# A mixture of experts whose tokens are fetched by an indirect DMA instead of one-hot matmuls, and whose expert outputs are stored and combined once at the end

### What is the reference?

```python
xn = rms_norm(x, g_norm)
logits = (xn @ w_router).astype(jnp.float32)
top_v, top_i = lax.top_k(logits, TOP_K)          # TOP_K = 2 of 8
top_w = jax.nn.softmax(top_v, axis=-1)
gate = jnp.sum(jax.nn.one_hot(top_i, N_EXPERTS) * top_w[..., None], axis=-2)
for e in range(N_EXPERTS):                       # D_FF_EXPERT = 3584
    he = jax.nn.silu(xn @ w_gate[e]) * (xn @ w_up[e])
    y = y + gate[..., e:e + 1] * (he @ w_down[e])
```

### What was edited?

**Tokens.** The normed tokens `xtk` are stored once to a DRAM buffer `xs` by POOL. For each item PE's `slots()` multiplies the one-hot matrix by a column of token numbers (three float32 products one column wide), DVE turns the result into row numbers `idx` (`slot_tokens`), and POOL fetches the 128 rows with one indirect DMA into `xgt` (`fetch_tokens`). PE's `tokens(half)` transposes them, four 128x128 blocks for each half, where the gathers stood. The one-hot matrix with the gates (`Pg`), `gates()`, `ptp` and `combine` are gone.

**Outputs.** Banks 4 and 5 are copied, unsplit, to `ybuf` (one half on ACT, one on DVE), which POOL stores to rows of a DRAM buffer `ys` (128 rows for each item). After the loop, six indirect DMAs fetch the two rows of each token into `expert_out` (`outrow` holds the row numbers), and DVE multiplies by the gate and adds to `acc`. Rows of `ys` of the four possible extra items are filled early in the kernel.

**Tables.** The steps that choose the extra items are done for all four at once; the gates and `outrow` are worked out behind the first `take_tokens`.

```diff
-            def gather(half):
-
+            def slots():
+                for t0, tn, tt in TOK:
+                    ins = pe.matmul(bank[7][:, 0:1], Pm[0:tn, tt, :], mc("tok")[0:tn, tt:tt + 1], start=(tt == 0), stop=(tt == 2))
+                ins.then_inc(S["misc_full"], 1)
+
+            def tokens(half):
                 for q in range(4):
                     m = half * 4 + q
-                    for t0, tn, tt in TOK:
-                        ins = pe.matmul(bank[6 + half][:, q * P:(q + 1) * P], xtk[0:tn, tt, m * P:(m + 1) * P],
-                                        Pm[0:tn, tt, :], start=(tt == 0), stop=(tt == 2))
+                    ins = pe.transpose(bank[6 + half][:, q * P:(q + 1) * P], xgt[:, m * P:(m + 1) * P], ident)
                 ins.then_inc(S["misc_full"], 1)
...
                 gate(0, lambda: pe.wait_ge(S["xg_ready"], it + 1))
-                pe.wait_ge(S["y_free"], it + 1)
-                combine(it, 0)
-                up(0, lambda: combine(it, 1))
-                combine(it, 2)
+                up(0)
                 for j in range(CE - 1):
-                    gate(j + 1, gates if j == 0 else None)
+                    gate(j + 1)
                     turn(j)
                     up(j + 1)
+                    if j == 0:
+                        pe.wait_ge(S["p_made"], it + 2)
+                        free(it, 1)
+                        slots()
+                        pe.wait_ge(S["y_free"], it + 1)
                     down(j)
                 turn(CE - 1)
-                pe.wait_ge(S["p_made"], it + 2)
-                free(it, 14)
-                gather(0)
+                pe.wait_ge(S["xgt_full"], it * 16 + 32)
+                free(it, SHARED - 2)
+                tokens(0)
                 down(CE - 1)
-                free(it, 15)
-                gather(1)
-            pe.wait_ge(S["y_free"], n_items + 1)
-            for tile in range(3):
-                combine(n_items, tile)
+                free(it, SHARED - 1)
+                tokens(1)
...
+            def slot_tokens(full):
+                v.wait_ge(S["misc_full"], full)
+                v.tensor_scalar(idx[:, :], bank[7][:, 0:1], float(T - 1), None, ALU.min).then_inc(S["idx_made"], 1)
+                v.memset(cols[0:1, 15:16], 0.0).then_inc(S["misc_free"], 1)
...
-                        low(yp[:, 1, 0:CW], bank[4][:, :], yp[:, 0, 0:CW])
-                        low(yp[:, 1, CW:D], bank[5][:, :], yp[:, 0, CW:D]).then_inc(S["y_free"], 1)
+                        v.tensor_copy(ybuf[:, CW:D], bank[5][:, :]).then_inc(S["y_free"], 1)
...
+            for t0, tn, tt in TOK:
+                v.wait_ge(out_full[tt], 32)
+                for k in range(2):
+                    ins = v.scalar_tensor_tensor(out=acc[0:tn, tt, :], in0=expert_out[0:tn, k, tt, :], scalar=gk[0:tn, tt, k:k + 1],
+                                                 in1=acc[0:tn, tt, :], op0=ALU.mult, op1=ALU.add)
...
+            def fetch_tokens(count):
+                g.wait_ge(S["xs_stored"], 48)
+                g.wait_ge(S["idx_made"], count)
+                g.indirect_dma_start(xgt, None, xs[:, :], bass.IndirectOffsetOnAxis(ap=idx[:, 0:1], axis=0)).then_inc(S["xgt_full"], 16)
...
+            with g.Fori(2, n_items + 2) as it:
+                fetch_tokens(it)
+                g.wait_ge(S["y_free"], it)
+                g.dma_start(ys[bass.ds(it * P - 2 * P, P), :], ybuf[:, :]).then_inc(S["y_stored"], 16)
+            g.wait_ge(S["y_stored"], n_items * 16 + 16 * EXTRA)
...
+            for t0, tn, tt in TOK:
+                for k in range(2):
+                    g.indirect_dma_start(expert_out[0:tn, k, tt, :], None, ys[:, :],
+                                         bass.IndirectOffsetOnAxis(ap=outrow[0:tn, k, tt:tt + 1], axis=0)).then_inc(out_full[tt], 16)
```

More of the change, by code:

```diff
@@ L133, in build @@
             pass
-        sb("below", [P, ARENA - 4 * D - 4 * CW - 2 * T])
-        yp = sb("yp", [P, 2, D], F32R)
-        ptp = sb("ptp", [P, 2, T], F32R)
+        sb("below", [P, ARENA - 3 * D - 4 * CW])
+        ybuf = sb("ybuf", [P, D])
         xgp = sb("xgp", [P, 2, D], F32R)
@@ L234, in build, with table @@
         hh = [area(7168, CW), area(7680, CW)]
-        Pm, Pg = area(10240, 3, P), area(10624, 3, P)
+        Pm = area(10240, 3, P)
+        xgt = area(3072, D)
+        xs = nc.dram_tensor("xs", [T, D], F32, kind="Internal").ap()
+        ys = nc.dram_tensor("ys", [ITEMS * P, D], F32, kind="Internal").ap()
+        expert_out = mring[:, 3:6, :].rearrange("p h n -> p (h n)").rearrange("p (k t n) -> p k t n", k=2, t=3)
         gfin = area(9216, D)
         sl = [area(6144, CW), area(6656, CW)]
[L238 to L248, removed]
+        rt = area(8192, 544)
+        taken = [0]
+        def table(*dims):
+            n = math.prod(dims)
+            v = rt[:, taken[0]:taken[0] + n]
+            taken[0] += n
+            return v.rearrange("p (a b) -> p a b", a=dims[0]) if len(dims) == 2 else v
+        lg, mk, pos, oh1, oh2, top, idf = (table(3, E) for _ in range(7))
+        gk, cnt, fl, cum, nf, posI = table(3, 2), table(E), table(2 * E), table(2 * E), table(8), table(3, ITEMS + 1)
+        sel, part16 = table(EXTRA, 2 * E), table(EXTRA, 2 * E)
+        kb, pos2, rB, row, rsel = table(EXTRA), table(3, 2 * E), table(E), table(3, E), table(3, E)
+        rowf = table(2, 3)
+        wide48 = area(6144, 3, EXTRA, 2 * E)
+        idx = sb("idx", [P, 1], U32)
+        outrow = sb("outrow", [P, 2, 3], U32)
         idu = sb("idu", [P, 3, 8], U32)
@@ L268, in build @@
         half_full = [sem(f"half_full{k}") for k in range(HALVES)]
+        out_full = [sem(f"out_full{tt}") for tt in range(3)]
         w_in, w_out = i["w_in_a"][0], i["w_out_a"][0]
@@ L355, in wview, with shared_at, freed_at, turn_use @@
             return home(name)[:, 0:k * n].rearrange("p (c n) -> p c n", c=k)
-        SHARED = 6 + 1 + CE + 2
+        SHARED = CE + 1 + 2
+        def shared_at(it, use):
+            return it * SHARED + 3 + use + 1
+        def freed_at(it, use):
+            return it * (SHARED - 1) + 2 + use + 1
+        def turn_use(j):
+            return j if j == 0 else j + 1
         def place(h):
@@ L907, in free @@
                 else:
[L908 to L917, removed]
+                    pe.wait_ge(S["misc_free"], freed_at(it, use - 2 + (use == 0)))
             with pe.Fori(0, n_items) as it:
@@ L959, in down @@
                         ins.then_inc(S["used"], 1)
[L961 to L968, removed]
+                pe.wait_ge(S["misc_free"], freed_at(it, -1))
                 gate(0, lambda: pe.wait_ge(S["xg_ready"], it + 1))
-                pe.wait_ge(S["y_free"], it + 1)
-                combine(it, 0)
-                up(0, lambda: combine(it, 1))
-                combine(it, 2)
+                up(0)
                 for j in range(CE - 1):
-                    gate(j + 1, gates if j == 0 else None)
+                    gate(j + 1)
                     turn(j)
                     up(j + 1)
+                    if j == 0:
+                        pe.wait_ge(S["p_made"], it + 2)
+                        free(it, 1)
+                        slots()
+                        pe.wait_ge(S["y_free"], it + 1)
                     down(j)
                 turn(CE - 1)
-                pe.wait_ge(S["p_made"], it + 2)
-                free(it, 14)
-                gather(0)
+                pe.wait_ge(S["xgt_full"], it * 16 + 32)
+                free(it, SHARED - 2)
+                tokens(0)
                 down(CE - 1)
-                free(it, 15)
-                gather(1)
-            pe.wait_ge(S["y_free"], n_items + 1)
-            for tile in range(3):
-                combine(n_items, tile)
+                free(it, SHARED - 1)
+                tokens(1)
         @block.vector
@@ L1415, in _ @@
             link(v.tensor_tensor(cum, cum, fl, ALU.subtract))
[L1416 to L1427, removed]
-            v.tensor_copy(ints[0:1, 0:2 + EXTRA], nf[0:1, 0:2 + EXTRA]).then_inc(S["tables_ready"], 1)
+            extras = lambda a: a.unsqueeze(1).to_broadcast([P, EXTRA, 2 * E])
+            link(v.tensor_tensor(sel, extras(cum), mc("jidx").rearrange("p (j x) -> p j x", j=EXTRA), ALU.is_equal))
+            link(v.tensor_tensor(sel, sel, extras(fl), ALU.mult))
+            link(v.tensor_tensor(part16, sel, extras(mc("eidx")), ALU.mult))
+            link(v.reduce_sum(nf[:, 1:1 + EXTRA], part16, AX.X))
+            v.tensor_copy(ints[0:1, 0:2 + EXTRA], nf[0:1, 0:2 + EXTRA]).then_inc(S["tables_ready"], 1)
+            link(v.tensor_tensor(part16, sel, extras(mc("kbase")), ALU.mult))
+            link(v.reduce_sum(kb, part16, AX.X))
+            link(v.tensor_copy(pos2.rearrange("p a (e k) -> p a e k", k=2), pos.unsqueeze(3).to_broadcast([P, 3, E, 2])))
+            link(v.tensor_tensor(wide48, pos2.unsqueeze(2).to_broadcast([P, 3, EXTRA, 2 * E]),
+                                 sel.unsqueeze(1).to_broadcast([P, 3, EXTRA, 2 * E]), ALU.mult))
```

(28 more changed lines are left out.)

75 lines of the change are left out of this document (38 added, 37 removed).

### What does the profiler show before the change?

The page is one execution under the profiler, slowest core; times in us unless marked ns, Lnnn a source line. Parts: engine busy times, 40 slices in busy tenths (PEclk is TensorE's granted clock), DMA queues, the critical chain, the costliest instruction groups (busy, mean ns, idle before and its releaser), DMA issues.

```text
span 1936.2 us, 24440 instructions
## 1 busy us (share of the span) xinstructions
PE 1817.4 (94%) x8890; PEld 1451.9 (75%) x8890; DVE 1244.4 (64%) x1330; ACT 932.9 (48%) x826; POOL 64.0 (3%) x113
## 2 busy tenths in 40 slices
PE   5999968999988888889999999999999999999997
PEld 3746746999965555668888888888888888888885
DVE  2102675444333443358878888888788888787986
ACT  1100112443311222207767767677677677676775
POOL 2000020000112100000000000000000000000000
PEclk9995558999998899859999999999999999999998
DMA  9610033334751105208979979989799799798992
GB/s 271 248 51 1 1 33 101 135 120 121 216 162 59 55 1 212 106 1 294 374 290 354 376 270 375 355 290 377 286 360 373 272 373 374 272 372 290 357 374 94
DMA packets 214815, 437.91 MB, mean 226 GB/s; under 512 B 10517, under 2 KB 44890, under 8 KB 214762
## 3 DMA queue, kind: packets, MB, share of 16 engines
q1 hardware_dynamic: 209034, 428.96, 62.5%
q0 software_dynamic: 4448, 7.67, 2.3%
q10 hardware_dynamic: 1280, 0.54, 0.2%
HBM read 433.21 MB, written 3.93 MB: 226 GB/s over the span
## 4 chain that ended last, share of the span: by engine, by line
PE 92%; DVE 5%; DMA 1%; issue 1%; ACT 1%; SPq 0%; DVEq 0%; ACTq 0%
PE bank L426 17%; PE bank L428 17%; PE bank L427 17%; PE bank L422 9%; PE wide L890 4%; PE wide L426 3%; PE wide L427 3%; PE wide L428 3%; PE bank L856 2%; PE bank L606 2%; PE bank L744 1%; PE wide L945 1%; PE wide L435 1%; PE wide L553 1%; PE bank L461 1%
## 5 line engine op out<-in xcount | busy, mean ns | idle before, releaser
L1001 DVE TENSOR_TENSOR wpart<-mring,wpart 128x2048 fp32r<-128x2048 f32 x339 | 775.8, 2289 | 151.1 <-ACT wpart L1701 150.0
L1701 ACT ACTIVATE wpart<-mring 128x2048 fp32r<-128x2048 f32 x336 | 644.4, 1918 | 196.3 <-PE bank L428 106.0
L426 PE MATMUL bank<-wpart,xgp 128*128 128x512 f32 x896 | 356.4, 398 | 1.5 <-DVE cols L1440 1.5
L428 PE MATMUL bank<-wpart,xgp 128*128 128x512 f32 x896 | 350.4, 391 | 0.0
L427 PE MATMUL bank<-wpart,xgp 128*128 128x512 f32 x896 | 349.9, 391 | 0.0
L426 PEld LDWEIGHTS bank<-wpart,xgp 128*128 128x128 f32 x896 | 168.8, 188 | 36.9 <-issue 1.8
L428 PEld LDWEIGHTS bank<-wpart,xgp 128*128 128x128 f32 x896 | 168.8, 188 | 36.2
L427 PEld LDWEIGHTS bank<-wpart,xgp 128*128 128x128 f32 x896 | 169.1, 189 | 33.5
L426 PE MATMUL bank<-ffparts,wpart 128*128 128x288 f32 (+1 forms) x528 | 159.5, 302 | 5.3 <-DVE ffparts L1001 4.2
L427 PE MATMUL bank<-ffparts,wpart 128*128 128x288 f32 (+1 forms) x528 | 156.9, 297 | 0.0
L428 PE MATMUL bank<-ffparts,wpart 128*128 128x288 f32 (+1 forms) x528 | 156.4, 296 | 0.0
(11 more groups left out here) (362 smaller groups left out, 2238.1 us busy)
## 6 DMA issues: line engine op xcount, KB each, us to landing
mring<-in_w_gate_m SPq DMA_DIRECT2D x114, 1024.0 KB, 5.2
mring<-in_w_up_m SPq DMA_DIRECT2D x113, 1024.0 KB, 5.5
mring<-in_w_down_m SPq DMA_DIRECT2D x112, 1024.0 KB, 5.1
ring<-in_w_in_a SPq DMA_DIRECT2D x6, 2048.0 KB, 24.3
ring<-in_w_down_d SPq DMA_DIRECT2D x8, 1344.0 KB, 6.8
ring<-in_w_gate_d SPq DMA_DIRECT2D x5, 2048.0 KB, 8.9
ring<-in_w_up_d SPq DMA_DIRECT2D x5, 2048.0 KB, 8.8
ring<-in_cache_ckv SPq DMA_DIRECT2D x40, 128.0 KB, 2.1
```

The source lines that it names most:

```text
L426: pe.matmul(o, a[0], b[0], start=start, stop=False)
L428: return pe.matmul(o, a[0], b[1], start=False, stop=stop)
L1001: return v.tensor_tensor(dst, src, high.bitcast(F32), ALU.subtract)
L1701: a.activation(wpart[:, stage(h), 0, :], mring[:, place(h % IH), :], ACT.Copy).then_inc(S["hi_ready"], 1)
```

### How long did it take before?

| | before |
|---|---|
| median of 3 runs | 1940.05 us (1935.65 to 1940.15) |
| profiled execution: its time, its span | 1937.86 us, 1936.2 us |
| busy: PE, DVE, ACT, POOL | 94%, 64%, 48%, 3% |
| weights read in the loop | 336 halves of 1 MiB, 8 items |

### Did it help?

Change in run time: -3.5%.

The changed kernel takes 1870.13 us (median of four runs, 1865.22 to 1874.52), beside 1939.88 us for the kernel before in the same session (four runs). The ratio is 0.9651, with a 95% interval from 0.9629 to 0.9673: faster by 3.5%, against a predicted 1865 us.

The account below looks back on a forecast made before the run. PE was taken to bound the kernel. Items -70, start -5.2 and tail +2 gave -73.2 against the profiled 1937.86: 1864.7, stated as 1865 us, with an 8-in-10 range of 1846 to 1892.

Parts of the forecast that it names:

- An item: PE per item: -12.7 gathers and combine, +0.9 transposes, +0.5 slot products, +1.3 and +0.8 waits; -9.2 us, period about 121.8.
- The two waits: PE stalls uncovered in each item: 1.3 us before down(6) for DVE's hhp, 0.8 before half 4 at the next item's start.
- the term of the slot products: PE in each item: three one-column products, six passes, 0.5 to 1.0 us, taken as 0.5.
- the second wait: PE at half 4 of the next item: 0.8 us stall, previously covered by the second gather and two of the combines.
- Start: Start of the loop: gate(0) 7.7 us earlier, less 2.5 for the clock; -5.2 us, from -9.5 to +3.5.
- the low clock: After gate(0) starts: PE idling during the fetch might prolong the low clock, costing 0 to 7.7 us; 2.5 taken.
- Tail: From the end of down(6) to the end of the span: 26.2 us instead of 24.2, +2, bounds -3 to +12.
- The mis-sized term: In the tail, two result gathers of 128 rows: issued 0.9 us apart, landed 3 us later, to 11.7 after down(6).
- The transfers as the bound: Rival in the item loop: DMA limits; 124.2 us an item and 1884 at 363 GB/s, 1898 at 358; chance 0.14.
- Paid by the row: Rival for POOL's indirect DMAs: each row costs issue time, gain gone at 0.104 us a row; chance 0.09.
- That the waits are not there: Rival in each item: ACT and DVE run ahead, 2.1 us less, 1848 us; chance counted as part of the forecast.
- No change, with another engine that paces the item at 131: Rival in the item loop: some engine other than PE holds the period at 131 us; chance 0.02.

Follow-up runs that it names:

- experiment 3: Changed kernel with turn(6) moved between the halves of down(5) and a one-element silu heading ACT's loop; median 1849.52 us, ratio 0.9544 to the kernel before.
- experiment 4: Changed kernel with stored outputs kept but tokens laid out by one-hot matmuls as before, nothing fetched; median 1921.49 us, ratio 0.9921 to the kernel before.
- experiments 1 to 4: Against the changed kernel, 1: turn(6) between down(5)'s halves, 1859.72 us; 2: one-element silu heading ACT's loop, 1866.48 us; experiment 3 and experiment 4 as listed.
- experiment 5: Changed kernel with each item's fetch issued five times, four into unread space, tokens(0) waiting for all five; executed once, period 122.58 us against 122.52.

### Why was the prediction right, point by point?

**An item: -8.5 us instead of -9.2.** The two waits came where they were predicted, 1.4 instead of 1.3 and 0.7 instead of 0.8. Too small was the term of the slot products: 0.65 for six passes of one column, where I took 0.5 out of 0.5 to 1.0 (chain of the changed kernel, below, at 879.27; on PE's timeline 0.74 from their start at 879.11 to the next matmul's). What the two waits cost was too small as well: experiment 3 gets 2.54 back for them, the slower matmuls behind them included, where I had 2.1. With these two, -12.7 + 0.9 + 0.74 + 2.54 is the -8.5 measured. What I said covered the second wait, "the second gather and two of the combines", was half wrong: by experiment 4 the gather covers nothing there. It changes no number, since the change removes both.

From the start of `gate(0)` to the end of the last `down(6)` are 982.2 us (853.33 to 1835.49); before, they were 1046.5 (865.47 to 1911.95): **-64.3**, predicted -70.

**Start: -7.1 instead of -5.2.** The chain of waits of the changed kernel (start, us, what), beside the earlier trace rows:

```profile
836.96 4.00 PE bank L444 x18
...
842.77 1.53 PE wide L909 x6
...
844.62 0.84 issue
845.46 4.34 DMA arena<-xs,idx
849.84 1.98 PE wide L915 x8
...
853.33 0.79 PE bank L448
...
857.96 0.43 PE bank L449
...
858.69 0.23 PE bank L448
...
879.27 0.65 PE wide L909 x6
```

The fetch takes 4.34 us from issue to landing, between the two bounds 2.7 and 7.0 and close to the 4.5 I took. From the slots' start to `gate(0)` are 10.6 us where I had 8.9: the slots take 1.53, not 1.0, POOL issues 0.84 late, and from landing to `gate(0)` are 3.5, not 3. Against that, the matmuls change from 0.43 to 0.23 us at 858.4, 5.05 us behind the start of `gate(0)`; before it was 4.95. So the low clock lasted no longer, and the 2.5 us that I set aside for it were not spent. The slots also start 1.0 us earlier behind the product before them (L444) than the gather did: that one started at 842.04 before, and the gather 6.85 us later:

```profile
842.04 3.99 PE bank L422 x18
```

**Tail: +4 instead of +2.** From the end of `down(6)` are 28.2 us instead of 24.2. The chain of waits there:

```profile
1838.49 2.92 DMA ys<-ybuf
...
1841.83 0.98 POOL mring L1819
...
1845.61 6.37 DMA mring<-ys,outrow
```

And DVE's timeline:

```profile
1848.25 2.60 DVE L1485 SCALAR_TENSOR_TENSOR arena<-mring,arena 128x1024 f32<-128x1024 f32 x2 [7.27 <-DMA mring<-ys,outrow]
1852.01 5.10 DVE L1485 SCALAR_TENSOR_TENSOR arena<-mring,arena 128x1024 f32<-128x1024 f32 x4 [1.16 <-DMA mring<-ys,outrow]
```

The result is copied 2.3 us behind `down(6)`, as predicted, and stored after 5.9, where I had 6.5. The mis-sized term is the gathers. POOL needs 1.24 to 1.29 us from one to the next, not 0.9, and they land later side by side than I had it (3 us behind the end of an issue): the fourth 6.37 us after its start, where the fetch alone took 4.34. The first pair is there 12.8 us behind `down(6)`, not 11.7 (the steps that I wrote down add up to no more than 11.3), and DVE then waits 1.16 more for the second pair, which I had counted as landed. The six multiply-adds have the 1.28 taken for them.

**The sum.** -64.3 - 7.1 + 4.0 is -67.4. The profiled executions differ by 72.5; the other 5.1 us were there before the mixture, when L444 started at 836.96 instead of 842.04. They arise in the attention stage; windows of the kernel before and of the changed one, 600 to 700 us:

```profile
600.00:700.00 100.00, 84.11 (x375) 54.95 (x374) 44.59 (x152) 21.81 (x57) 15.33 (x28) 0.90 0.15 44
```

```profile
600.00:700.00 100.00, 83.10 (x395) 54.04 (x396) 47.73 (x160) 22.68 (x60) 15.41 (x28) 0.97 0.15 44
```

The granted clock was 0.97 there in this execution and 0.90 before. The experiments 1 to 4, with the same code in this stage, have 0.86 to 0.90 and reach L444 at 843.7 to 845.5; experiment 5, again with the same code, has 0.97 and reaches it at 837.9. I read the 5 us as a run's luck with the clock, which also fits that the median lies 5 us above the profiled execution; why the clock differs, and why experiments 2 and 4 reach L444 1.7 us later than the kernel before at the same 0.90, is left open.

So it is luck that the profiled execution, 1865.22 us, meets the 1864.7 of my sum: the item gained 5.7 us less than I had and the tail lost 2.0 more, the start gave 1.9 back, and the attention stage, which my sum did not touch, made up 5.1 of the 5.8 that were missing. Nor does 1865 follow from that sum as a median: I read the median as 2.2 above the profiled execution and did not add it. The mechanism was right, work taken off PE less two waits uncovered: the medians differ by 69.7, close to the 67.4 of the three stretches, where I had 73.2.

**The rivals.** The transfers as the bound: refuted up to 385 GB/s by experiment 5. The Trainium skill (DMA: Bandwidth & Descriptors, Where 436 GB/s comes from) has about 358 GB/s per core as the limit there; the item's 369 and the experiment's 385 disagree. Paid by the row: where no split runs beside them, 128 rows are issued in 0.94 to 1.05 us and 32 rows in 0.87 to 0.88 (POOL's timeline, 845.46 and 1841.83 to 1848.04), so a row is worth some 0.001 to 0.002 us, a fiftieth or less of the 0.104 at which this would have decided. That the waits are not there: they were, but they could be taken away, and experiment 3 then measures 1849.5 where I had 1848 for a kernel without them. No change, with another engine that paces the item at 131: refuted by the period of 122.52.

### What carries over to other kernels?

Before work is taken off the engine that sets the pace, list what finishes under it on the other engines: here 12.7 us went from each item and 2.1 came back as waits, both on work that ACT and DVE could do in another order, and a hand-moved turn and one dummy activation gave back 2.5. A cover counts only if the covered engine doesn't wait for the same work (the gather stood in ACT's way as much as in PE's). Gathers that stand at the end of the chain are priced by their landing beside one another and by the gap between their issues, not by one issue and one landing.

### What did the runs show of the hardware?

**An indirect DMA's issue waits for DVE.** POOL's timeline of the changed kernel, the first fetch and one in the loop:

```profile
845.46 1.05 POOL L1802 DMA_INDIRECT arena<-xs,idx  x1 [15.41 <-DVE idx L1403]
...
1010.48 2.69 POOL L1802 DMA_INDIRECT arena<-xs,idx  x1 [29.28 <-DVE idx L1403]
```

In experiment 5, two of the five issues on POOL, and DVE's splits beside them:

```profile
1014.39 2.38 POOL L1814 DMA_INDIRECT arena<-xs,idx  x1 [0.30 <-issue]
1017.08 2.99 POOL L1814 DMA_INDIRECT arena<-xs,idx  x1 [0.30 <-issue]
```

```profile
1013.67 2.29 DVE L1006 TENSOR_TENSOR wpart<-mring,wpart 128x2048 fp32r<-128x2048 f32 x1 [0.42 <-ACT wpart L1707]
1016.96 2.29 DVE L1006 TENSOR_TENSOR wpart<-mring,wpart 128x2048 fp32r<-128x2048 f32 x1 [0.99 <-ACT wpart L1707]
```

In experiment 4, the second gather of the result on POOL, and the split beside it:

```profile
1898.56 2.15 POOL L1818 DMA_INDIRECT mring<-ys,outrow  x1 [0.30 <-issue]
```

```profile
1897.58 2.29 DVE L1007 TENSOR_TENSOR wpart<-mring,wpart 128x2048 fp32r<-128x2048 f32 x1 [1.11 <-ACT wpart L1708]
```

The issue of 128 rows takes 0.94 to 0.98 us while DVE is idle (the first four gathers of the changed kernel's tail), 1.05 at 845.46, beside DVE operations of 0.23 us, and 2.4 to 3.0 in the loop. Each of the two of experiment 5 ends 0.81 to 0.82 us after the split beside it (1016.77 behind 1015.96, 1020.07 behind 1019.25), whenever it began; the five of this item take 2.68, 2.38, 2.99, 2.49 and 2.50, not one price. The gather of experiment 4 ends 0.84 us after its split (1900.71 behind 1899.87). A multiply-add of DVE (128x1024, 1.28 us at 1904.14 in experiment 4) does the same: the issue of 32 rows that begins beside it at 1904.68 takes 1.48 us instead of 0.87 to 0.88 and ends 0.74 us after it. The Trainium skill (SBUF — State Buffer, Who interferes with whom) says that a DVE instruction with two inputs in SBUF contends with a GpSimd instruction that reads SBUF. The split and the multiply-add are of that kind, and the indirect issue has row numbers in SBUF to read: the rows agree, though they do not show that it is this read that waits. It costs nothing in the changed kernel, where `tokens(0)` comes 82 us behind the issue (1092.48). In the tail of experiment 4 the 2.15 us stand on the chain of waits, 1.2 more than the gathers beside it.
